# Mixing waits tile by tile, and a small bias product is split over two row quarters

### What does this kernel compute?

```python
attn_out = dilated_mixture_attention(q, k, v).reshape(Bb, S, ATTN_WIDTH)
mixed = jnp.concatenate([conv_out, attn_out], axis=-1) @ w_out[l]
x = x + gt1 * mixed
h2 = modulate(rms_norm(x, g_ffn[l]), sh2, sc2)
...
logits = hf @ w_router + b_router
top_val, top_idx = lax.top_k(logits, TOP_K)
gates = jax.nn.softmax(top_val, axis=-1)
...
return act @ w_down[e] + b_down[e]      # per expert, then weighed by its gate
```

### What was edited?

TensorE no longer waits for all eight tiles of attention and for the load of `b_down` ahead of the mixing loop. Tile t of the output product waits for t + 1 tiles of attention (the first also for the reads of the last scores, which stand in the same PSUM), and the load of `b_down` is waited for at the first bias product. `b_down` now lies as two halves of 512 columns on partitions 0 to 31 and 32 to 63, loaded by two DMAs; the gates are turned twice, by `matmul` with the identity, onto the same partitions; and the two products of 512 columns read one half each.

```diff
@@ -161,7 +161,7 @@
         h2T = [part(at_v + i * D, D, k=KD) for i in range(2)]
         acc_sb = [part(at_v + 2 * D + i * D, D) for i in range(2)]
         square = part(at_trig, D)
-        b_down_sb = arena[0:NE, at_trig + D:at_trig + 2 * D]
+        b_down_sb = arena[0:2 * NE, at_trig + D:at_trig + D + HALF]
         gate2_b = part(at_u + 2 * D, D)
         g_cols = part(at_u + 3 * D, TT * NE * 4).bitcast(BF16).rearrange("p (t e n) -> p t e n", t=TT, e=NE)
         gates = part(at_mask, TT * NE, t=TT)
@@ -235,7 +235,7 @@
         picked_b = sb("picked_b", [P, 2, NE], BF16)
         so_far = sb("so_far", [P, NE])
         so_far_b = sb("so_far_b", [P, 2, NE], BF16)
-        gatesT = sb("gatesT", [NE, P])
+        gatesT = sb("gatesT", [2 * NE, P])
         total_rT = gatesT[0:HEADS, :]
         place_e = sb("place_e", [P, TT])
         g_e = sb("g_e", [P, TT, 8], BF16)
@@ -488,7 +488,8 @@
                             channel_multiplier=1).then_inc(S["spread_m_made"], 1)
             pool.wait_ge(S["weighed_a"], PAIRS)
             pool.wait_ge(S["weighed_b"], PAIRS)
-            pool.dma_start(b_down_sb, b_down).then_inc(S["b_down_loaded"], 16)
+            for h in range(2):
+                pool.dma_start(b_down_sb[h * NE:(h + 1) * NE, :], b_down[:, h * HALF:(h + 1) * HALF]).then_inc(S["b_down_loaded"], 16)
 
             def index_columns():
                 rest_i = g_rest.rearrange("p t e -> p (t e)").bitcast(I32)
@@ -987,7 +988,7 @@
 
             def copy_gates(t):
                 dve.wait_ge(S["placed"], t + 1)
-                V.tensor_copy(gatesT[:, :], bank[3][0:NE, P:2 * P]).then_inc(S["gatesT_made"], 1)
+                V.tensor_copy(gatesT[:, :], bank[3][0:2 * NE, P:2 * P]).then_inc(S["gatesT_made"], 1)
 
             def enlist(t):
                 b = t % 2
@@ -1420,8 +1421,6 @@
 
             mixT = [conv[:, ct, :] for ct in range(CT)] + [attnT[:, f, :] for f in range(QT)]
             pe.wait_ge(S["conv_out"], CT)
-            pe.wait_ge(S["attn_made"], TT)
-            pe.wait_ge(S["b_down_loaded"], 16)
             pe.wait_ge(S["consts_made"], 1)
 
             def turn_xn(s):
@@ -1435,6 +1434,9 @@
 
             for t in range(TT + 2):
                 if t < TT:
+                    pe.wait_ge(S["attn_made"], t + 1)
+                    if t == 0:
+                        pe.wait_ge(S["score_masked"], 2 * PAIRS)
                     if t >= 1:
                         pe.wait_ge(S["mix_read"], t)
                     for i in range(4):
@@ -1446,7 +1448,8 @@
                 if t >= 2:
                     s = t - 2
                     pe.wait_ge(S["picked_made"], s + 1)
-                    M.transpose(bank[3][0:NE, P:2 * P], gates[:, s, :], ident[:, :])
+                    for h in range(2):
+                        M.matmul(bank[3][h * NE:(h + 1) * NE, P:2 * P], gates[:, s, :], ident[:, :], start=True, stop=True)
                     product(bank[3][:, 2 * P:2 * P + NE], ((before_m[:, :], picked_b[:, s % 2, :]),
                                                            (ones_b[:, :], so_far_b[:, s % 2, :]))).then_inc(S["placed"], 1)
                     if s == TT - 1:
@@ -1457,10 +1460,12 @@
                 if t >= 2:
                     s = t - 2
                     pe.wait_ge(S["gatesT_made"], s + 1)
+                    pe.wait_ge(S["b_down_loaded"], 32)
                     if s >= 1:
                         pe.wait_ge(S["bd_read"], 2 * s)
                     for h in range(2):
-                        M.matmul(half(1 + h), gatesT[:, :], b_down_sb[:, h * HALF:(h + 1) * HALF], start=True, stop=True).then_inc(S["bd_summed"], 1)
+                        rows_h = slice(h * NE, (h + 1) * NE)
+                        M.matmul(half(1 + h), gatesT[rows_h, :], b_down_sb[rows_h, :], start=True, stop=True).then_inc(S["bd_summed"], 1)
                 if 1 <= t <= TT:
                     s = t - 1
                     pe.wait_ge(S["h2_low"], s + 1)
```

### What did one profiled run look like?

The page is one execution under the profiler, slowest core; times in us unless marked ns, Lnnn a source line. Parts: engine busy times, 40 slices in busy tenths (PEclk is TensorE's granted clock), DMA queues, the critical chain, the costliest instruction groups (busy, mean ns, idle before and its releaser), DMA issues.

```text
span 2402.1 us, 44668 instructions
## 1 busy us (share of the span) xinstructions
PE 2288.4 (95%) x17208; PEld 1911.8 (80%) x17209; DVE 1078.4 (45%) x2772; ACT 447.7 (19%) x906; POOL 247.0 (10%) x336
## 2 busy tenths in 40 slices
PE   6999999998976999999999999999999999999994
PEld 3444466667855898988999999999999999999993
DVE  6499327662665454544434334333333233333222
ACT  3110013550111212121111211111111111111012
POOL 3000000001000111111111111011010000000002
PEclk9999997999987999999999999999999999999997
DMA  9732000002219999999999999887887777777734
GB/s 307 235 117 76 18 1 1 1 1 73 84 57 300 338 329 319 330 317 330 315 307 312 305 304 307 268 260 233 261 257 227 223 227 228 226 213 231 231 88 155
DMA packets 467187, 505.12 MB, mean 210 GB/s; under 512 B 19384, under 2 KB 452232, under 8 KB 467112
## 3 DMA queue, kind: packets, MB, share of 16 engines
q1 hardware_dynamic: 445792, 467.69, 60.6%
q0 software_dynamic: 19200, 35.32, 6.0%
q10 hardware_dynamic: 2120, 1.04, 0.2%
HBM read 491.38 MB, written 47.19 MB: 224 GB/s over the span
## 4 chain that ended last, share of the span: by engine, by line
PE 90%; DVE 3%; SPq 3%; DMA 2%; issue 1%; POOL 1%; ACTq 0%; POOLq 0%; ACT 0%; DVEq 0%
PE bank L1201 50%; PE wide L1520 17%; PE wide L1201 10%; PE bank L1520 4%; PE wide L1486 2%; PE wide L1338 2%; PE bank L1365 1%; SPq L377 1%; PE bank L1380 1%; SPq L356 1%; PE bank L1235 1%; DVE arena L878 1%; PE bank L1463 1%; DMA ring<-in_w_ada 0%; PE bank L1397 0%
## 5 line engine op out<-in xcount | busy, mean ns | idle before, releaser
L1201 PE MATMUL bank<-arena,ring 128*128 128x128 f32 (+6 forms) x8448 | 1174.8, 301 | 2.7 <-ACT arena L711 1.8
L1201 PEld LDWEIGHTS bank<-arena,ring 128*128 128x128 f32 x8448 | 1103.2, 191 | 68.5 <-issue 67.3
L1520 PE MATMUL wide<-ring,arena 128*32 128x256 f32 (+1 forms) x3200 | 419.8, 380 | 0.0
L1520 PEld LDWEIGHTS wide<-ring,arena 128*32 128x32 f32 (+1 forms) x3200 | 331.6, 147 | 73.4 <-issue 3.0
L1159 DVE TENSOR_SCALAR arena<-bank,bias_e 128x256 f32<-128x256 f32 x256 | 123.8, 484 | 538.1 <-PE bank L1201 537.8
L728 ACT ACTIVATE arena<-arena 128x256 f32<-128x256 f32 x256 | 106.6, 416 | 1240.0 <-DVE arena L1159 1240.0
L1120 DVE SCALAR_TENSOR_TENSOR arena<-wide,here,arena 128x512 f32<-128x512 f32 (+3 forms) x91 | 58.7, 645 | 363.0 <-PE wide L1520 362.6
L522 POOL TENSOR_TENSOR settled<-minus_half 1x1 f32<-1x1 f32 x99 | 18.4, 186 | 1387.5 <-DVE arena L1120 858.0
L818 DVE SCALAR_TENSOR_TENSOR arena<-arena,conv_cols 128x1024 f32<-128x1024 f32 x120 | 154.2, 1285 | 4.3
L711 ACT ACTIVATE arena<-wide,ada,scale 128x256 f32<-128x256 f32 x264 | 126.9, 560 | 128.2 <-PE wide L1486 128.2
L1161 DVE TENSOR_SCALAR arena<-bank,bias_e 128x256 f32<-128x256 f32 x256 | 121.8, 476 | 0.0
(11 more groups left out here) (275 smaller groups left out, 1451.0 us busy)
## 6 DMA issues: line engine op xcount, KB each, us to landing
ring<-in_w_gu SPq DMA_DIRECT2D x256, 1024.0 KB, 7.8
ring<-in_w_down SPq DMA_DIRECT2D x128, 1024.0 KB, 7.5
ring<-in_w_ada SPq DMA_DIRECT2D x24, 1024.0 KB, 11.1
ring<-in_w_in SPq DMA_DIRECT2D x10, 1024.0 KB, 8.2
arena<-in_x SPq DMA_DIRECT2D x16, 512.0 KB, 4.9
ring<-in_w_out SPq DMA_DIRECT2D x4, 1024.0 KB, 5.3
xn_rows<-arena SPq DMA_DIRECT2D x8, 512.0 KB, 2.6
sum_rows<-arena SPq DMA_DIRECT2D x8, 512.0 KB, 2.8
```

What stands on the lines that cost most here:

```text
L1201: ins = M.matmul(ps, w, m, start=i == 0, stop=i == len(pairs) - 1)
L1520: ins = M.matmul(ps[bank_q][at:at + m, col:col + PIECE], actT[:, k, token:token + m], w[:, k, :], start=k == 0, stop=k == FT - 1)
```

### What were the times without the change?

| what | before |
|---|---|
| device time, median of three | 2405.28 us |
| the profiled execution: its own time, and its span | 2403.8 us, 2402.1 us |
| TensorE busy in the span | 2288.4 us (95%) |
| share of TensorE in the chain that ended last | 90% |
| output product of tile 2 on the chain, 64 instructions from 583.93 us | 13.82 us |
| turning of the gates of one tile (L1449), 128 columns, one instruction | 0.11 us |
| 64 instructions of 256 columns that fill 32 columns of the array each (L1520) on the chain | 3.59 us |
| granted TensorE clock, 500 to 540 us, 540 to 546 us, 546 to 560 us, 560 to 580 us | 1.00, 0.87, 0.81, 1.00 |
| granted TensorE clock, 690 to 706 us, 707 to 715 us | 0.86, 0.50 |

### Did it help?

New time over old: 0.9981, so close to no change.

The changed kernel takes 2402.33 us (median of 21 runs), the kernel before 2406.58 us in the same session (21 runs): a ratio of 0.9981, 95% interval 0.9975 to 0.9987, so 4.3 us are gained where 12.6 us were forecast. The profiled executions have spans of 2400.4 us after and 2402.1 us before.

What follows compares the result with a forecast made beforehand. The kernel was taken to be bound by TensorE from the end of attention to the seventh output product. Terms 6.9 + 4.8 + 1.9 - 0.95 = 12.6 us gave 2392.7 us, range 2389.0 to 2397.5 us.

Steps and rivals of the forecast that it cites:

- the 5.1 us of waiting for the load of the biases: Ahead of mixing: TensorE's idle 5.1 us go, since the first tile's product needs neither bias; part of 6.9 us.
- the first output product: Start of mixing: without the idle time ahead it runs at full clock, 1.8 us more, within the 6.9 us.
- the tail: After the last output product: the half-clock bias product gives 1.9 us, two added gate turnings cost about 0.4 us.
- five bias products on the chain at full clock: Mixing: row quarters overlap, each product falls from 1.91 to about 0.96 us, 4.8 us in all.
- the added turning: Gate turning in mixing: four instructions for one, 0.22 for 0.11 us, costing 0.55 us over five tiles.
- the expert stage, shifted as a whole: Behind mixing: the expert stage starts earlier as a whole and should keep the full 12.6 us.

### Why was the prediction wrong?

**What held.** It was forecast that the 5.1 us of waiting for the load of the biases would go and that the first output product, then not behind an idle stretch, would run at full clock: 6.9 us. The stretch from the end of attention to the second output product fell from 23.25 to 16.60 us, 6.65 us, and with the changed waits alone it was 16.60 us too. For the tail, the part behind the last output product where a bias product runs at half clock, 1.5 us net were forecast, and the stretch fell by 1.5 us (29.35 to 27.83 us). That the two agree is in part luck: the product gave 1.70 us (3.78 to 2.08 us) for the forecast 1.9, the turning and counting ahead of it took 0.35 us more for the forecast 0.2, and the logits behind it became 0.43 us shorter (3.73 to 3.30 us, at a granted clock of 0.59 for 0.50), which nobody had forecast.

The section "What's actually happening" of "TensorE: Matmul & The Clock Gate" in the Trainium skill says that "the default state is throttled, and activity releases the throttle"; the 15.61 us after 5.11 us of idle time, at a granted clock of 0.81, against 14.08 us with no idle time ahead, agree.

**The step that failed: the five bias products on the chain at full clock would each give 0.95 us, 4.8 us in all, against 0.55 us for the added turning.** (A bias product is that of the turned gates and `b_down`, one for each tile, now split over two quarters of the array's rows.) Instead mixing became 1.8 us longer (126.72 to 128.51 us), a miss of 6.0 us. A second miss, 2.4 us at the start of the experts, is told below. The two are about what the forecast was too high by: 12.6 us were forecast and 4.3 us measured.

The main cause: the bias product was in the chain, but there was no room behind it. After each output product, TensorE's own work (turning of gates and rows, bias product) and VectorE's path (copy of the gates, weighing of the output product, modulation of the rows that the logits read) ended together, TensorE last by almost nothing: VectorE had finished 0.15 us ahead of the logits, and the handover from VectorE to TensorE takes 0.14 us in the chain of the changed kernel. The pairs of products did overlap on the row quarters, 1.13 us for 1.98 us in the timeline, 0.85 us less where 0.95 us were forecast; TensorE then stood idle 0.90 us and waited for VectorE. What shows that the product was worth nothing in mixing: in the kernel before, with it cut from 512 to 16 columns, the first tile took 18.86 us as before, with 1.40 us of idle time (the later ones took 20.49 us, as the granted clock fell behind the idle times). And with the split but a single turning, four tiles took 18.86 us each.

**The second part of the same step: the added turning.** It was priced as TensorE's time, 0.22 us for 0.11 us. It measured 0.34 us on the chain. More important is where it stands: VectorE copies the turned gates, once TensorE has turned them and counted the places, before it weighs the new output product. The copy now starts 0.60 us after the start of the turning, for 0.35 us before, and the turning itself starts 0.10 us later behind the output product (13.91 us after its start, for 13.81 us). Together that is, but for 0.01 us, the 0.34 us by which a tile became longer, and it went in full onto VectorE's path, the one that now ends last. With VectorE's copy moved behind the weighing and all else of the change kept, the period fell from 19.20 to 18.87 us; with a single turning it fell to 18.86 us. The split alone, without the changed waits, made the whole kernel 2.2 us slower (ratio 1.0012, 1.0003 to 1.0021), and the changed waits alone took 2400.97 us where the kernel before took 2406.93 us, 6.0 us less.

"TensorEngine Tiling (Array Packing)" in the Trainium skill, section "PSUM Bottleneck", says that tiling speeds up TensorE but not the emptying of PSUM, which can become the limit. This case agrees in kind: both operations of VectorE that came into the chain, 1.21 and 1.04 us, read PSUM. Here they were at the limit already, so the speed-up bought nothing.

**The forecast that the expert stage, shifted as a whole, would keep the gain: not quite.** When the tables of the visits were due, 6.4 us had been gained since the end of attention. From there to the second visit both kernels take the same (63.07 and 63.18 us), and behind that the changed kernel takes 3.1 us more. 2.4 us of it lie in one place, the first down product of the experts with the turning of rows ahead of it. Timeline of TensorE before, then after:

```profile
784.28 0.65 PE L1486 MATMUL wide<-ident,arena 128*128 128x128 f32 x4 [1.78 <-issue]
784.87 3.66 PE L1520 MATMUL wide<-ring,arena 128*32 128x256 f32 x64
```

```profile
779.49 1.11 PE L1491 MATMUL wide<-ident,arena 128*128 128x128 f32 x4 [4.82 <-issue]
780.52 5.61 PE L1525 MATMUL wide<-ring,arena 128*32 128x256 f32 x64
```

TensorE waits there for the gathered rows of the next visit, 1.78 us before and 4.82 us after, and starts again below full clock: the granted clock from the turning to the end of the down product was 0.62 (779.4 to 786.1 us), and 1.00 before (784.2 to 788.5 us). The wait is longer because the first visit's matmuls took 14.55 us where they had taken 16.18 us and began 6.2 us earlier, while the rows came only 4.8 us earlier: TensorE's lead was turned into idle time, and behind it stood a slower product. Across the eight traces (two of the kernel before, one of the changed kernel, five of variants) this product took 3.66 us (both of before), 4.64, 4.64, 5.35, 5.61, 5.84 and 6.02 us, and with it and the turning ahead of it taken out, the time from the second visit to the end of the span is the same within 0.8 us in all eight. That the slow start costs these 2.4 us is shown. What brings it on is not. The kernel with the split alone, which has no lead to lose, had it too (4.57 us of idle time, 5.84 us), and the length of the wait alone does not decide it: with the single turning 2.50 us of idle time were followed by 5.35 us, in the second trace of the kernel before 2.57 us by 3.66 us. Whether the change brings it on in every execution stays open.

**The part ahead of the change.** The profiled execution after reaches the end of attention 1.5 us later than that before, in code that is the same; 1.4 us of it is one stretch of 60 transposes, 8.14 us for 6.76 us. A second trace of the kernel before reached it 0.9 us later than the first. These 60 transposes took 6.76 us in one of the changed variants, too, and 8.42 us in the variant with the narrowed bias product, whose code is that of before up to there. So it is not the change. It accounts for 1.5 us of what the spans (1.7 us apart) fall short of the medians (4.3 us apart). The other 1.1 us lie in no stretch of these two traces; the trace of before is of an execution of 2403.8 us, 2.8 us below that kernel's median.

### What carries over to other kernels?

A piece in the chain of waits is worth its length only down to the next engine's end: ahead of pricing a cut, look up when each operand of the next step was ready, and count the handover (0.15 us here) as no slack. An operation added to TensorE also has to be priced on the engine that reads its result: ask what that engine does next, and whether it could do it first. Take a wait for data out from ahead of work that doesn't read the data: with no new work this alone gained 6.0 us here, where the whole change gained 4.3 us, and the product behind it ran at full clock (14.08 us for 15.61 us).

### What did the runs show of the hardware?

- With the bias product narrowed from 1.98 to 0.61 us, TensorE stood idle 1.40 us in each tile, and from the second such tile on the logits behind it took 3.56 us for 2.02 us, at a granted clock of 0.54; the kernel became 4.7 us slower with less work. With a bias product of 1.13 us and 0.90 us of idle time at the same place the clock stayed at 1.00. Which of the two, the idle time or the lighter work ahead of it, made the difference was not separated.
- Two 32-row products of 512 columns side by side took 1.13 us for 1.98 us at full clock, and 2.08 us for 3.78 us at half clock. The row quarters overlap as halves do: in attention eight instructions of 512 columns that alternate between two row halves took 1.92 us on the chain, where four on one row quarter took 1.91 us.
- Turning 32 columns of gates twice by f32 `matmul` onto two column quarters (four instructions) held the chain 0.34 us, against 0.11 us for one `transpose`. The two small bf16 products behind took 0.18 to 0.19 us each either way. One `transpose` of 64 columns showed the same 0.27 us in the timeline as one of 32.
